# Decoder step on one core: the sample stage moved behind the front, with part of the gates' projection computed between its page transposes

## The chip, the cores and the metric

The kernel runs on one core of a Trainium2 chip. The metric is the device time of one execution in microseconds (us).

## The reference

One layer of a hybrid decoder, all in float32, over 1024 prompt rows and 64 sample rows (8 sequences of 8 new tokens, each with 4096 past positions). Cut to what matters here:

```python
h = rmsnorm(x, norm_g); z = h @ w_in          # 1088 rows, 5120 columns: q, k, v of both branches, then 2048 of gates
gate = sigmoid(g + b_gate)
o_a = dilated_mixture(qa, ...)                # windows (128, 1), (512, 4), (2048, 16)
o_b = stick_breaking_block(qb, ...)           # a[t,s] = sigmoid(z) * prod(1 - sigmoid(z')) over the keys between
m = gate[0] * (o_a @ w_proj_a) + gate[1] * (o_b @ w_proj_b)
x = x + m @ w_o; x = x + conv_ffn(rmsnorm(x)) # then the last norm
```

For a sample row the keys of the stick-breaking branch come from a paged pool through a page table (32 pages of 128 positions for each sequence, 256 KB a page), those of the dilated branch from three window caches. The caches, shifted by the 8 new rows, are outputs as well.

## The kernel before

`program` (L2319) runs five stages one after the other. Each ends in a barrier of all engines; every engine has a hand-written order of work, and semaphores join them.

**Front** (`front_stage`, L146). Row tiles are normed, transposed and split into a high and a low part (`hT_hi`, `hT_lo`), and every product is three fp32r passes. Six column blocks of 512 of `w_in` are projected for nine row tiles each (`project`, L443, matmuls at L469; the ninth tile, of 64 rows, takes a short form at L457) and stored to the scratch `zs`. Then come the gates: 16 blocks of 128 columns, computed transposed, each of 24 weight pairs by three row chunks of 364, 364 and 360 (`transposed_product`, L495, matmuls at L499), a Sigmoid, and a store to `gs`. GpSimd (POOL) loads the weights into two buffers (L248) and after each of its last eight loads issues one 4 MB cache copy (L249).

**Dilated** (`prompt_dilated_stage`, L555) and **stick** (`prompt_stick_stage`, L853) compute the prompt's two branches. Both leave `oT` in the scratch `oTd` at their end. The stick stage's SyncE (SP) and POOL queues also load the pages of the first two sample steps and POOL issues the 16 smaller cache copies.

**Sample** (`sample_stage`, L1113). 24 steps: for each of the 8 sequences two stick steps of 16 pages and one window step of 13 tiles (4 + 4 + 4 + 1). The 16 tiles of a step are four groups. SP loads groups 0 and 1, POOL groups 2 and 3 (`load_pages`, L1090): a page is one DMA of 256 KB at an index read from the table, a window group is one DMA of up to 1 MB. There are four places of a whole step each, so the wait is on the step four before:

```python
if k >= SLOTS:                                   # SLOTS = 4
    eng.wait_ge(consumed, k - SLOTS + 1)         # consumed counts finished values(k)
```

TensorE (PE) goes through `turn(k + 1)` (L1471, the transposes of the keys at L1480: eight of 128x128 for each group, four to each of two PSUM banks, which ScalarE (ACT) and VectorE (DVE) move away, L1213 and L1215), `carry(k)`, `turn_weights(k)` (L1547), `scores(k + 1)` (L1493, or L1498 to L1510 for a window step) and `values(k)` (L1557), and then for some steps `turn_out`. `new_rows` and `new_sums` come before step 0. `move`, `suffix_sums` and `weights` follow in fixed order on DVE.

**Tail** (`tail_stage`, L1623): output projections, gates, norm and feed-forward.

Of the kernel before, what the change touches and what calls it, by code (L numbers as in the profile page):

```python
# [20 lines left out]
P = 128  # L21
# [30 lines left out]
FRONT = 2 * CHUNK  # L52

# [92 lines left out]
def front_stage(nc, K, a, o, hT_hi, hT_lo, zs, gs, copied):  # L146


    with stage(nc, "fr") as s:
        w_in, b_gate = a["w_in"], a["b_gate"]  # L150
        XS = 3
        work = s.sb("work", [P, XS * D])
        xt = work[:, 0:XS * D].rearrange("p (u d) -> p u d", u=XS)
        xn = K["lead"][:, :].rearrange("p (u d) -> p u d", u=2)
        gt = work[:, 0:2 * ROWS].rearrange("p (u r) -> p u r", u=2)
        gain = s.sb("gain", [P, D])
        ss, var, std, r, t1, t2, rstd = (s.sb(n, [P, RT]) for n in ("ss", "var", "std", "r", "t1", "t2", "rstd"))
        cos_t, sin_t = s.sb("cos", [P, RT * HD]), s.sb("sin", [P, RT * HD])
        raw = s.sb("raw", [P, 2, KD, WCH])
        w_hi, w_lo = s.sb("w_hi", [P, 2, KD, WCH], F32R), s.sb("w_lo", [P, 2, KD, WCH], F32R)  # L160
        zt = s.sb("zt", [P, 3, WCH])
        ra, rb = s.sb("ra", [P, WCH]), s.sb("rb", [P, WCH])
        bg = s.sb("bg", [P, 2 * D // P])
        h_new = s.sb("h_new", [P, KD, SROWS])
# [3 lines left out]
        gbank = [ps[:, 0:1536], ps[:, 1536:3072]]  # L168
        x_in, gain_in, rope_in, bg_in = [s.sem(f"x_in{i}") for i in range(XS)], s.sem("gain_in"), s.sem("rope_in"), s.sem("bg_in")
        first_in, raw_in = [s.sem(f"first_in{i}") for i in range(4)], [s.sem(f"raw_in{i}") for i in range(2)]  # L170
# [6 lines left out]
        g_ready, g_done = s.sem("g_ready"), s.sem("g_done")  # L177
        g_stored = [s.sem(f"g_stored{i}") for i in range(2)]
        PLAIN, ROPED, NG = 3, 3, 2 * D // WCH
        NZ = PLAIN + ROPED  # L180
        NCH = NZ + NG
        column = [(ROPED + p) * WCH for p in range(PLAIN)] + [p * WCH for p in range(ROPED)] + [(NZ + p) * WCH for p in range(NG)]
# [3 lines left out]
        def stored(p, t):  # L186

            return (64 if t % 3 == QT % 3 else 48) * p + 16 * (t // 3)
# [3 lines left out]
        def _(sp):  # L192
# [14 lines left out]
            sp.dma_start(sin_t[:, :], a["sin"]).then_inc(rope_in, 16)  # L207
            load_x(3)
            load_x(4)
            for p in range(NZ):  # L210
                for t in range(RT):
                    if p == 0 and t + 5 < RT:
                        load_x(t + 5)
                    if p < PLAIN:
                        sp.wait_ge(copy_done, p * RT + t + 1)
                    else:
                        sp.wait_ge(rope_done, (p - PLAIN) * RT + t + 1)
                    if t < QT:
                        sp.dma_start(zs[t * P:t * P + P, column[p]:column[p] + WCH], zt[:, t % 3, :]).then_inc(z_stored[t % 3], 16)
                    for h in range(2 if t == QT else 0):  # L220
                        c0 = column[p] + h * HC
                        sp.dma_start(zs[SEQ:ROWS, c0:c0 + HC], zt[h * SROWS:(h + 1) * SROWS, t % 3, 0:HC]).then_inc(z_stored[t % 3], 16)
            for g in range(4 * NG):
                if g == 4:
                    sp.wait_ge(tp_ready, RT)
                    for i in range(3):
                        sp.wait_ge(z_stored[i], stored(NZ, i))
                    for i, c in enumerate((QA, KA)):
                        sp.dma_start(K["lead"][:, i * D:(i + 1) * D].rearrange("p (t c) -> p t c", t=4),
                                     zs[0:4 * P, c:c + 256].rearrange("(t p) c -> p t c", p=P)).then_inc(K["lead_in"], 16)  # L230
                sp.wait_ge(g_done, 2 * g + 2)
                sp.dma_start(gs[g], gt[:, g % 2, :]).then_inc(g_stored[g % 2], 16)
            for i in range(3):
                sp.wait_ge(z_stored[i], stored(NZ, i))
            for i in range(2):
                sp.wait_ge(g_stored[i], 16 * (D // P))

        @block.gpsimd
        def _(pool):
            for i in range(4):  # L240
                pool.dma_start(raw[:, 0, 2 * i:2 * i + 2, :], w_view[:, 2 * i:2 * i + 2, column[0]:column[0] + WCH]).then_inc(first_in[i], 16)
            pool.dma_start(bg[:, :], b_gate).then_inc(bg_in, 16)
            pool.dma_start(raw[:, 1, :, :], w_view[:, :, column[1]:column[1] + WCH]).then_inc(raw_in[1], 16)
            for p in range(2, NCH):
                pool.wait_ge(lo_done, 4 + p - 2)
                if p - 2 < NZ:
                    pool.wait_ge(z_ready, (p - 1) * RT)
                pool.dma_start(raw[:, p % 2, :, :], w_view[:, :, column[p]:column[p] + WCH]).then_inc(raw_in[p % 2], 16)  # L248
                pool.dma_start(o["s3"][p - 2, 0:WINDOWS[2] - NS, :], a["cache3"][p - 2, NS:WINDOWS[2], :]).then_inc(copied, 16)  # L249

        @block.scalar
        def _(act):
# [11 lines left out]
            def h_head(t):  # L264
                n, u = rows_of(t), t % 2
                act.wait_ge(tp_ready, t + 1)
# [3 lines left out]
                act.activation(hT_hi[:, :, t * P:t * P + n],  # L270
# [3 lines left out]
            def first_head(i):  # L274
                act.wait_ge(first_in[i], 16)
                act.activation(w_hi[:, 0, 2 * i:2 * i + 2, :], raw[:, 0, 2 * i:2 * i + 2, :], ACT.Copy).then_inc(hi_done, 1)

            def head(p):
                act.wait_ge(raw_in[p % 2], 16 * ((p + 1) // 2 if p % 2 else p // 2))
                act.activation(w_hi[:, p % 2, :, :], raw[:, p % 2, :, :], ACT.Copy).then_inc(hi_done, 1)  # L280

            def copy(p, t):
                c = HC if t == QT else WCH
                act.wait_ge(z_ready, p * RT + t + 1)
                if p * 3 + t // 3:
                    act.wait_ge(z_stored[t % 3], stored(p, t))
                act.activation(zt[:, t % 3, 0:c], zbank[t % 3][:, 0:c], ACT.Copy).then_inc(copy_done, 1)
# [25 lines left out]
            for p in range(1, PLAIN):  # L313
                for t in range(RT):
                    copy(p, t)
                    if t == 4:
                        head(p + 1)
            for p in range(PLAIN, NZ + 1):
                act.wait_ge(z_ready, p * RT)
                head(p + 1)  # L320
            act.wait_ge(bg_in, 16)
            for c in range(NG):
                for j in range(4):
                    g = c * 4 + j
                    act.wait_ge(g_ready, g + 1)
                    if g >= 2:
                        act.wait_ge(g_stored[g % 2], 16 * (g // 2))
                    act.activation(pieces(gt[:, g % 2, 0:FRONT]), front(gbank[g % 2]), ACT.Sigmoid,
                                   bias=bg[:, g:g + 1]).then_inc(g_done, 1)
                    act.activation(gt[:, g % 2, FRONT:ROWS], back(gbank[g % 2]), ACT.Sigmoid,  # L330
                                   bias=bg[:, g:g + 1]).then_inc(g_done, 1)
# [2073 lines left out]
```

## Time and profile before

| | |
|---|---|
| median of 3 runs | 2073.17 us (2069.66 to 2075.06) |
| profiled execution, first to last instruction | 2072.7 us |
| PE busy | 1904.4 us (92%) |
| DVE, ACT, POOL busy | 995.9, 591.6, 116.1 us |
| DMA | 274.09 MB, mean 132 GB/s |
| front | 0 to 515.3 us, of it the gates from 317.0 |
| dilated, stick | 515.3 to 642.4, to 781.9 |
| sample | 781.9 to about 1084 |
| tail | the rest |

The span is 0.5 us below the median of the runs. A stage's limits are the first instructions behind the barriers. The strings of the profile's second part cut the span into 40 slices of 51.8 us, a digit being a tenth of busy share, or of the full clock for PEclk.

### The profile page before, as it was taken

The page shows a single profiled execution, that of the slowest core. Times are in us where ns is not written, and L with a number is a line of the kernel's source. Part 1 is how long each engine was busy: PE and PEld are TensorE (multiplying, and loading weights), DVE is VectorE, ACT ScalarE, POOL GpSimd, SP SyncE. Part 2 cuts the span into 40 slices and gives each one's busy share as a digit, 9 for nine tenths or more (in the row PEclk, how much of TensorE's full clock was granted, in tenths as well). Part 3 has the DMA queues.
Part 4 walks back from the last instruction along what each step waited for, and adds up shares of the span by engine and source line. Part 5 has one row for each costly group of instructions (what it writes and reads, how often), then busy time and mean ns, then how long its engine had stood idle before and what let it go on. Part 6 is the DMA issues. An engine that isn't in the chain of part 4 may idle for free. (4 is left out here: it accounts for less than half of the span.)

```text
span 2072.7 us, 31712 instructions
## 1 busy us (share of the span) xinstructions
PE 1904.4 (92%) x11702; PEld 1612.2 (78%) x11702; DVE 995.9 (48%) x1976; ACT 591.6 (29%) x982; POOL 116.1 (6%) x210
## 2 busy tenths in 40 slices
PE   7999999998787767888877999999999999999996
PEld 6777779998455444565647889999999999999995
DVE  5213441000573854555548455465555546555547
ACT  4221001111854752333323133221231122123113
POOL 0000000000001101232200001000000000000000
PEclk9999999999787877999988999999999999999998
DMA  5444449311715706999945514221021022102102
GB/s 214 170 165 165 170 170 343 125 54 52 174 14 179 254 1 237 341 344 349 335 181 191 189 37 132 62 61 34 26 61 40 21 60 61 37 23 61 41 11 105
DMA packets 134911, 274.09 MB, mean 132 GB/s; under 512 B 23625, under 2 KB 76506, under 8 KB 130778
## 3 DMA queue, kind: packets, MB, share of 16 engines
q1 hardware_dynamic: 113434, 154.33, 22.5%
q0 software_dynamic: 21376, 118.38, 16.1%
q8 instruction: 68, 1.11, 0.2%
q14 instruction: 33, 0.27, 0.0%
HBM read 243.24 MB, written 78.97 MB: 155 GB/s over the span
## 5 line engine op out<-in xcount | busy, mean ns | idle before, releaser
L2032 DVE TENSOR_TENSOR tl_x<-tl_x,tl_ps 128x512 f32<-128x512 f32 (+1 forms) x198 | 135.0, 686 | 195.6 <-PE tl_ps L2247 192.7
L499 PE MATMUL tl_ps<-tl_T_lo,tl_up_hi 128*128 128x364 f32 (+1 forms) x1008 | 222.3, 329 | 0.0
L499 PE MATMUL tl_ps<-tl_T_hi,tl_up_lo 128*128 128x364 f32 (+1 forms) x1008 | 222.3, 329 | 0.0
L499 PE MATMUL tl_ps<-tl_T_hi,tl_up_hi 128*128 128x364 f32 (+1 forms) x1008 | 222.2, 329 | 0.0
L499 PEld LDWEIGHTS tl_ps<-tl_T_hi,tl_up_hi 128*128 128x128 f32 x1008 | 174.9, 188 | 1.4
L499 PEld LDWEIGHTS tl_ps<-tl_T_hi,tl_up_lo 128*128 128x128 f32 x1008 | 174.8, 188 | 0.0
L499 PEld LDWEIGHTS tl_ps<-tl_T_lo,tl_up_hi 128*128 128x128 f32 x1008 | 174.7, 188 | 0.0
L469 PE MATMUL fr_ps<-fr_w_hi,h_hi 128*128 128x512 f32 x384 | 153.9, 401 | 2.6 <-DVE h_lo L365 2.6
L469 PE MATMUL fr_ps<-fr_w_lo,h_hi 128*128 128x512 f32 x384 | 152.5, 397 | 0.0
L469 PE MATMUL fr_ps<-fr_w_hi,h_lo 128*128 128x512 f32 x384 | 152.4, 397 | 0.0
L2247 PE MATMUL tl_ps<-tl_dn_lo,tl_f_hi 128*128 128x512 f32 x360 | 140.3, 390 | 0.0
L2247 PE MATMUL tl_ps<-tl_dn_hi,tl_f_hi 128*128 128x512 f32 x360 | 140.2, 390 | 0.0
L2247 PE MATMUL tl_ps<-tl_dn_hi,tl_f_lo 128*128 128x512 f32 x360 | 140.2, 389 | 0.0
L376 DVE TENSOR_TENSOR fr_w_lo<-fr_raw,fr_w_hi 128x4096 fp32r<-128x4096 f32 x9 | 39.8, 4424 | 172.2 <-ACT fr_w_hi L280 172.1
L1822 ACT ACTIVATE tl_c<-tl_ps,tl_cb,tl_cw 128x728 f32<-128x728 f32 x43 | 41.3, 960 | 248.4 <-PE tl_ps L499 240.8
L1835 ACT ACTIVATE tl_f_hi<-tl_c 128x1088 fp32r<-128x1088 f32 x21 | 23.4, 1115 | 294.2 <-DVE tl_c L2022 294.2
L1215 DVE COPY pg_kt<-sm_tbank 128x512 f32<-128x512 f32 x96 | 63.1, 657 | 63.9 <-PE sm_tbank L1480 63.4
L469 PEld LDWEIGHTS fr_ps<-fr_w_hi,h_hi 128*128 128x128 f32 x384 | 72.7, 189 | 21.9 <-DVE h_lo L365 3.0
L703 DVE CUSTOM_DVE_ANT_0 pd_pr<-pd_sbank,pd_mask 128x128 f32<-128x128 f32 (+1 forms) x96 | 29.9, 349 | 122.9 <-PE pd_sbank L795 122.3
L469 PEld LDWEIGHTS fr_ps<-fr_w_hi,h_lo 128*128 128x128 f32 x384 | 72.6, 189 | 17.6
L499 PE MATMUL fr_ps<-h_hi,fr_w_lo 128*128 128x364 f32 (+1 forms) x384 | 86.2, 332 | 0.0
L469 PEld LDWEIGHTS fr_ps<-fr_w_lo,h_hi 128*128 128x128 f32 x384 | 72.6, 189 | 16.9
(300 smaller groups left out, 3428.7 us busy)
## 6 DMA issues: line engine op xcount, KB each, us to landing
out_s<-in_cache POOLq DMA_DIRECT2D x8, 4080.0 KB, 20.4
all_lead<-in_w_up SPq DMA_DIRECT2D x44, 512.0 KB, 4.6
fr_raw<-in_w_in POOLq DMA_DIRECT2D x9, 2048.0 KB, 8.8
pg_pages<-in_pool SPq DMA_DIRECT2D x64, 256.0 KB, 4.4
pg_pages<-in_pool POOLq DMA_DIRECT2D x64, 256.0 KB, 4.6
sm_pages<-in_pool POOLq DMA_DIRECT2D x64, 256.0 KB, 4.8
sm_pages<-in_pool SPq DMA_DIRECT2D x64, 256.0 KB, 4.7
zs<-fr_zt SPq DMA_DIRECT2D x48, 256.0 KB, 2.0
```

Of the source, the lines that this page charges most:

```text
L376: dve.tensor_tensor(w_lo[:, p % 2, :, :], raw[:, p % 2, :, :], w_hi[:, p % 2, :, :].bitcast(F32), ALU.subtract).then_inc(lo_done, 1)
L469: last = pe.matmul(zbank[t % 3], h[:, k, t * P:t * P + P], w[:, p % 2, k, :], start=(m == 0), stop=(m == 3 * KD - 1))
L499: last = pe.matmul(out[:, n * 512:n * 512 + b - a], lhs, rhs[:, a:b], start=(i == 0), stop=(i == len(pairs) - 1))
L703: dve.tensor_tensor_reduce(out=pr[:, hp, at[u] + h * wide:at[u] + h * wide + wide], in0=sbank[:, bank:bank + wide], in1=mask[:, m0:m0 + wi ...
L1215: eng.tensor_copy(dst, src).then_inc(moved[1], 1)
L1822: act.activation(pieces(c[:, k, 0:FRONT]), front(u), ACT.Identity, bias=cb[:, ds(j + k * FT, 1)], scale=cw[:, 2, ds(j + k * FT, 1)]).then_ ...
L1835: act.activation(f_hi[:, u, :], c[:, 1, :], ACT.Copy).then_inc(f_hi_done, 1)
L2032: dve.tensor_tensor(x, x, banks[m % len(banks)][0:n, :], ALU.add).then_inc(added, 1)
L2247: last = pe.matmul(dps[0:n, k * 512:k * 512 + 512], x, w[:, k * 512:k * 512 + 512], start=(q == 0), stop=(q == 5))
```

## The change

The order of the stages becomes front, sample, dilated, stick, tail.

- **Gates.** The front computes them for rows 640 to 1087 alone (448 columns, one matmul for each weight pair, 16 blocks), with weights of 128 columns from the ACT queue through three buffers. Rows 0 to 639 are done in the sample stage as 32 products of 24 matmuls of 320 columns, cut into 96 pieces of 8. Four pieces stand before step 0, one behind each group of `turn(k)` for k from 1. ACT takes exp(-(x + b)) of each product and DVE adds 1 and takes the reciprocal; ACT loads and halves the weights' high part, DVE the low part.
- **Pages.** Ten slots of one group (8 KB a partition) instead of four places of one step. The first ten groups are loaded in the front, after the last projection.
- **Front.** One weight buffer for the projections instead of two, the 64-row tile first in each block from the second on, and in full form in the first. Only five of the eight 4 MB copies are issued here; the other three go to POOL in the dilated stage, behind its loads.
- **Stick.** Its page loads go. The loads of `w_proj` and of the dilated `oT`, which stood at the end of the sample stage, are issued here, and its own `oT` stays in SBUF, so its store at the end goes.
- **Sample, the rest.** The values of the new rows go through two small buffers, `left` shares `soft`, the store of the sample's `oT` at the end goes, and the loads for the dilated stage's lead move here.

The diff, cut to its core:

```diff
+LATE = 640
+EARLY = ROWS - LATE
+PIECE = LATE // 2
+RING = 10
...
             pool.dma_start(bg[:, :], b_gate).then_inc(bg_in, 16)
-            for p in range(2, NCH):
-                pool.wait_ge(lo_done, 4 + p - 2)
+            for p in range(1, NZ):
+                pool.wait_ge(lo_done, 4 + p - 1)
...
+            pool.wait_ge(z_ready, NZ * RT)
+            pool.wait_ge(tp_ready, RT)
+            pool.wait_ge(K["table_in"], 16)
+            for k in range(2):
+                for g in (2, 3):
+                    load_pages(pool, K, a, k, g)
...
+            for q in range(NGATE):
+                pe.wait_ge(g_lo_done, q + 1)
+                if q >= 2:
+                    pe.wait_ge(g_done, q - 1)
+                m = 0
+                for k in range(KD):
+                    for w, h in three_passes(g_hi[q % 3], g_lo[q % 3], hB_hi, hB_lo):
+                        last = pe.matmul(gbank[q % 2], w[:, k, :], h[:, k, :], start=(m == 0), stop=(m == 3 * KD - 1))
+                        m += 1
+                last.then_inc(g_ready, 1)
...
+def ring_slot(k, g):
+    return (4 * k + g) % RING
+
+
+def load_pages(eng, K, a, k, g, consumed=None):
+    i, slot, b = 4 * k + g, ring_slot(k, g), k // 3
+    if i >= RING:
+        eng.wait_ge(consumed, (i - RING) // 4 + 1)
+    dst, landed = K["slots"][slot], K["page_in"][k % 3][g]
...
+            for k in range(3, STEPS):
...
+                store_gates(k - 3)
+                load_pages(sp, K, a, k, 0, v_done)
+                load_pages(sp, K, a, k, 1, v_done)
...
         def _(pool):
-            pool.wait_ge(own_in, 64)
-            load_pages(pool, G, a, (2, 3), 2, STEPS, v_done)
+            for k in range(2, STEPS):
+                load_pages(pool, K, a, k, 2, v_done)
+                load_pages(pool, K, a, k, 3, v_done)
...
+            def gate_shares(c):
+                dve.wait_ge(g_exp, c + 1)
+                dve.tensor_scalar(gt[:, c % 2, :], gt[:, c % 2, :], 1.0, None, ALU.add).then_inc(g_one, 1)
+                dve.wait_ge(g_one, c + 1)
+                dve.reciprocal(gt[:, c % 2, :], gt[:, c % 2, :]).then_inc(g_done, 1)
...
                     carried(k)
                     move_weights(k)
+                    gates(k)
...
                     last.then_inc(turned, 1)
+                    if hp and k:
+                        gate_piece(FIRST + (k - 1) * PER + g)
+
+            def gate_piece(i):
...
+                if i % 6 == 0:
+                    pe.wait_ge(g_lo_done, q + 1)
+                if part == 0 and c >= 1:
+                    pe.wait_ge(g_exp, c)
+                for m in range(8 * part, 8 * part + 8):
+                    w, h = three_passes(g_hi[u], g_lo[u], hA_hi, hA_lo)[m % 3]
+                    last = pe.matmul(gbank, w[:, m // 3, :], h[:, m // 3, n * PIECE:n * PIECE + PIECE],
+                                     start=(m == 0), stop=(m == 3 * KD - 1))
...
+            front_stage(nc, K, F, R, a, o, zs, gs, copied)
+            sample_stage(nc, K, F, S, a, zs, gs)
+        prompt_dilated_stage(nc, K, a, zs, scratch["ls"], oTd, lambda pool: copy_caches(pool, a, o, copied, (2,), 5))
         with ExitStack() as c1:
...
+            prompt_stick_stage(nc, K, early, a, zs, oTd, lambda pool: copy_caches(pool, a, o, copied, (0, 1)))
         tail_stage(nc, K, a, o, zs, gs, early)
```

## Rows read from the trace of the kernel before

**Rows 1.** The page's second part, PE's granted clock in 40 slices.
```profile
PEclk9999999999787877999988999999999999999998
```

**Rows 2.** Stretches: us, PE, PEld, DVE, ACT, POOL busy (instructions), clock, DMA share, GB/s.
```profile
318.00:414.00 96.00, 96.00 (x575) 96.00 (x574) 8.85 (x2) 17.94 (x18) 2.85 (x4) 1.00 0.67 250
644.00:700.00 56.00, 42.22 (x260) 27.61 (x260) 43.73 (x77) 36.83 (x81) 16.40 (x32) 0.80 1.00 330
958.00:994.00 36.00, 30.67 (x328) 20.75 (x325) 20.81 (x46) 12.60 (x25) 10.18 (x19) 1.00 0.98 348
```

**Rows 3.** PE's timeline in the sample stage: start, length, line, what it waited for.
```profile
817.84 1.09 PE L1480 MATMUL sm_tbank<-all_ident,sm_pages 128*128 128x128 f32 x8
...
909.19 1.09 PE L1480 MATMUL sm_tbank<-all_ident,sm_pages 128*128 128x128 f32 x8
...
913.44 1.17 PE L1480 MATMUL sm_tbank<-all_ident,sm_pages 128*128 128x128 f32 x8 [0.27 <-ACT pg_kt L1213]
...
917.15 1.94 PE L1557 MATMUL sm_obank<-pg_pages,sm_awT 128*32 128x256 f32 x32
...
1067.89 0.63 PE L1594 MATMUL sm_xbank<-sm_fold,sm_out 128*128 128x32 f32 x4
...
1071.62 3.70 PE L1557 MATMUL sm_obank<-sm_pages,sm_awT 128*32 128x256 f32 x32 [0.31 <-DVE sm_awT L1378]
```

**Rows 4.** Timelines of the SP and POOL queues, page loads of one step.
```profile
910.22 22.88 SPq L1102 DMA_DIRECT2D pg_pages<-in_pool  x16
...
910.71 0.54 POOL L1102 DMA_DIRECT2D pg_pages<-in_pool  x1 [9.49 <-issue]
...
921.44 0.54 POOL L1102 DMA_DIRECT2D pg_pages<-in_pool  x1 [0.99 <-issue]
```

**Rows 5.** DMA of 780 to 1090 us and one tile: KB each, us from issue to landing.
```profile
sm_pages<-in_pool POOLq DMA_DIRECT2D x64, 256.0 KB, 4.8
sm_pages<-in_cache POOLq DMA_DIRECT2D x4, 1024.0 KB, 12.3
DMA to landing us min/median/max: 2.7/4.5/13.4
```

**Rows 6.** Timeline at the projections' end and at the front's end.
```profile
309.66 0.40 PE L469 MATMUL fr_ps<-fr_w_lo,h_hi 128*128 128x512 f32 x1
309.89 0.39 PE L469 MATMUL fr_ps<-fr_w_hi,h_lo 128*128 128x512 f32 x1
...
312.31 3.67 PE L457 MATMUL fr_ps<-fr_raw,fr_h_new 128*64 128x256 f32 x32
...
317.03 0.73 PE L499 MATMUL fr_ps<-h_hi,fr_w_hi 128*128 128x364 f32 x3 [1.04 <-issue]
...
510.15 0.87 ACT L328 ACTIVATE fr_work<-fr_ps,fr_bg 128x728 f32<-128x728 f32 x1 [10.73 <-PE fr_ps L499]
...
515.36 1.94 PE L782 MATMUL pd_tbank<-all_ident,all_lead 128*128 128x128 f32 x8 [5.25 <-PEq L143]
```

**Rows 7.** DMA issues, the page (first three), then 318 to 414 us alone.
```profile
out_s<-in_cache POOLq DMA_DIRECT2D x8, 4080.0 KB, 20.4
all_lead<-in_w_up SPq DMA_DIRECT2D x44, 512.0 KB, 4.6
fr_raw<-in_w_in POOLq DMA_DIRECT2D x9, 2048.0 KB, 8.8
...
fr_raw<-in_w_in POOLq DMA_DIRECT2D x2, 2048.0 KB, 27.7
```

**Rows 8.** Reciprocals of two sizes on DVE: ns min/median/max, starts.
```profile
L730 DVE RECIPROCAL pd_least<-pd_total x2: 452/452/453, 574.7 to 608.8; 128x48 f32<-128x48 f32 x2
L1402 DVE RECIPROCAL sm_parts<-sm_xbank x8: 346/347/357, 869.5 to 1080.8; 128x32 f32<-128x32 f32 x8
```

**Rows 9.** A wait of the dilated stage, and the stick stage's last store.
```profile
DVE pd_top L718 <- DMA pd_every<-ls: 6.9, 2, 5.2
...
oTd<-ps_oT SPq DMA_DIRECT2D x1, 1024.0 KB, 3.9
```

More of the change, by code:

```diff
@@ L210, in _ @@
             for p in range(NZ):
-                for t in range(RT):
+                for i in range(RT):
+                    t = tile_at(p, i)
                     if p == 0 and t + 5 < RT:
@@ L221, in _ @@
+                    for h in range(2 if t == QT and p else 0):
                         c0 = column[p] + h * HC
[L222 to L232, printed above, removed]
+                        sp.dma_start(zs[SEQ:ROWS, c0:c0 + HC], zt[h * SROWS:(h + 1) * SROWS, i % 3, 0:HC]).then_inc(z_stored[i % 3], 16)
@@ L514, in pieces, with copy_caches @@
     return row.rearrange("p (n r) -> p n r", r=CHUNK)
-def copy_caches(pool, a, o, copied, groups):
+def copy_caches(pool, a, o, copied, groups, first=0):
     for g in groups:
         w = WINDOWS[g]
-        for b in range(NB):
+        for b in range(first, NB):
             pool.dma_start(o[f"s{g + 1}"][b, 0:w - NS, :], a[f"cache{g + 1}"][b, NS:w, :]).then_inc(copied, 16)
@@ L1144, in sample_stage @@
-        small_in, own_in, vnew_in = (s.sem(n) for n in ("small_in", "own_in", "vnew_in"))
+        kt = K["kt"]
+        rows = kt[0:SROWS].rearrange("p u x c -> p (u x c)")
+        (bias, bias_z, fold, after, same, mask, odds, soft, suffix, awT, nbias, factor, mx, nm, den, share, peak, top, tops4, parts,
+         out, qpad, new_kT, new_sp, new_aw, new_v, bias4, bias_c, own, own01, new_z, new_ex, spread, total, vnew, no_bg) = (S[n] for n in (
+             "bias", "bias_z", "fold", "after", "same", "mask", "odds", "soft", "suffix", "awT", "nbias", "factor", "mx", "nm", "den",
+             "share", "peak", "top", "tops4", "parts", "out", "qpad", "new_kT", "new_sp", "new_aw", "new_v", "bias4", "bias_c", "own",
+             "own01", "new_z", "new_ex", "spread", "total", "vnew", "no_bg"))
@@ L1263, in _ @@
                     if more:
-                        for e in range(0, 8, 2):
-                            move(act, k + 1, e)
+                        for g in range(4):
+                            move(act, k + 1, 2 * g)
+                            gates(k, g)
+                        gate_heads(k)
                     act.wait_ge(peak_done, b + 1)
@@ L1431, in _ @@
                     if more:
-                        for e in range(1, 8, 2):
-                            move(dve, k + 1, e)
+                        move(dve, k + 1, 1)
+                        move(dve, k + 1, 3)
                     if k >= 5:
                         place_shared(k // 3 - 1)
+                    if more:
+                        move(dve, k + 1, 5)
+                        move(dve, k + 1, 7)
                     read_out(k - 1)
@@ L1439, in _ @@
                     peaks(k)
+                    gates(k)
             place(NB - 1)
@@ L1521, in carry @@
                     pe.wait_ge(peak_done, k // 3)
+                if k >= 4 and k % 3 == 1:
+                    pe.wait_ge(x_done, 8 * (k // 3 - 1) + 4)
                 late = m % 2 == 0
-                last = pe.matmul(ybank[:, 128:129], after[:, :], suffix[:, m % 2, 0:1], start=True, stop=late)
+                last = pe.matmul(ybank[:, CARRY:CARRY + 1], after[:, :], suffix[:, m % 2, 0:1], start=True, stop=late)
                 if not late:
-                    last = pe.matmul(ybank[:, 128:129], same[:, :], suffix[:, (m - 1) % 2, 0:1], start=False, stop=True)
+                    last = pe.matmul(ybank[:, CARRY:CARRY + 1], same[:, :], suffix[:, (m - 1) % 2, 0:1], start=False, stop=True)
                 last.then_inc(carry_ready, 1)
@@ L2316, in _, with words @@
             last_down()
+def words(store, sizes):
+    return {name: store.sb(name, [P, *shape], dt) for name, shape, dt in sizes}
 def program(nc, a, o, scratch):
@@ L2330, in program @@
         K["lead"] = s.sb("lead", [P, 2 * D])
[L2331 to L2346 removed]
+        K["o_new"] = s.sb("o_new", [P, 4, SROWS])
```

524 lines of the change are left out of this document (314 added, 210 removed).

## The prediction

> **What bounds the kernel now.** I read the page's parts first, then the busy time by stretches, then the timelines of the stages that the change touches. In the front and the tail PE is never idle, and in the gates' stretch the weight loads are at 96.00 of 96.00 us too [rows 2]. The sample stage looks different: PE is busy for 30.7 of 36 us, the clock is full, and the DMA share is 0.98 at 348 GB/s [rows 1, 2]. In its timeline a group of eight transposes comes every (913.44 - 909.19) / 3 = 1.42 us, of which PE works about 0.86 (eight at 0.107) and waits some 0.3 for ACT or DVE to free the bank [rows 3]. Those gaps are what the gate pieces are to fill. No wait of PE in these rows names a DMA, because four places of a whole step let the queues run ahead. From the end of values(0) (817.84) to the end of values(22) (1067.89) lie 22 steps in 250.1 us, 11.4 each [rows 3].
>
> I call V the end of a values(k). All sums are made against the span, 2072.7 us; the median of the runs is 0.5 above it, which I leave out.
>
> **Front: 104 us less.** A matmul of 512 columns comes every 0.233 us (309.66 to 309.89) [rows 6], one of 363 every 96.0 / 575 = 0.167 [rows 2]: 0.456 ns a column in both, so 448 columns cost 0.204. Before, the gates ran from 317.03 to 510.15 [rows 6]. After, the first block's short tile of 3.67 us becomes a full one of 24 x 0.233 = 5.6, plus 1.9, and the wait of 1.04 before the gates goes: they start at 312.31 + 3.67 + 1.9 = 317.9 and take 16 x 24 x 0.204 = 78.3, to 396.2. The single weight buffer costs nothing: a load lands in 8.8 us [rows 7] while a block takes 8 x 24 x 0.233 + 3.7 = 48; without that cover it would be 9 plus the split each time. A product's weights (512 KB in pieces of 128 columns, like the feed-forward's, which land in 4.6 [rows 7]) have about 6 us from issue to need. But ten groups of pages are loaded just then: 16 DMAs on POOL, about 24 us at 1.53 each. Under such load another weight DMA took 27.7 instead of 8.8 [rows 7], three times, so 14 instead of 4.6. I add one late spell of 10 us (0 to 15). From the last gate to the next stage were 5.2 [rows 6], now 4.6 for the smaller Sigmoid. Front's end: 396.2 + 10 + 4.6 = 411 against 515.4.
>
> **Sample stage, the pieces.** A piece is 8 matmuls of 320 columns: at 0.146 each 1.17 us; if the weight load is the floor, at 0.167, 1.33. I take 1.2. Three of the four of a step stand where PE waits for the banks: a group becomes 0.86 + 1.2 = 2.06 instead of 1.42, plus 0.64; the fourth adds 1.2 less 0.2 of wait. Sum 3.0 a step, if nothing else were late.
>
> **Sample stage, the ring.** This decides. The load of step k's groups 2 and 3 waits for (4k + 2 - 10) // 4 + 1 = k - 1 finished values, that is for values(k - 2), and the next thing that PE does is turn(k). Groups 0 and 1 are released one step earlier. So the POOL queue may ask for half a step's pages only when PE begins to use that step. How long that takes is in the trace: after V = 909.2, SP issued at 910.22 and POOL at 910.71, 1.5 us later, and POOL's eight pages went out between 910.71 and 921.44, one each 1.53 us [rows 4]. A page lands 4.8 after issue (lowest 2.7) [rows 5]. As SP, which fetches two groups of the following step at the same time, is done first, I take 3.7. The last page lands at V + 1.5 + 7 x 1.53 + 3.7 = V + 15.9, and that of group 2 at V + 1.5 + 4.6 + 4.8 = 10.9. PE, having turned groups 0 and 1 by V + 4, stands until then. From the start of a stick step's last group to the end of values took 917.15 + 1.94 - 913.44 = 5.6 [rows 3]; with the piece instead of the bank's wait 6.5.
>
> With stalls the clock will not stay full. In the first half of the stick stage, where PE was busy for 42 of 56 us, the mean was 0.80 [rows 2], and here it works 4 x 0.86 for the transposes, 4.7 for the rest and 4.8 for the pieces, 13 of some 23. I divide by 0.78: 8.3. A step with pages then takes 15.9 + 8.3 = 24.2. A window step asks POOL for 1.25 MB in two DMAs beside SP's pages. Those of 1 MB landed in 12.3 [rows 5]; half of 348 GB/s gives 7.4 and a latency of 1 to 2. I take V + 10 (6.5 to 13.8); behind it come group 2, a piece, a short group, a piece, and the rest, 8.3 / 0.78 = 10.6, so 20.6. Of the 22 steps 14 are of the first kind and 8 of the second: 14 x 24.2 + 8 x 20.6 = 503.6, that is 253.5 more than the 250.1 before.
>
> The Trainium skill, in "TensorE: Matmul & The Clock Gate", part on the oscillation, says that waits for a DMA throttle the array again on every tile of a loop. The rows agree that the clock is lost in stages with waits, but there it was a part and not all of the time; by the rule every chain behind a stall would be at the low level, which is the third rival below.
>
> DVE's added work hides in the same stall: its reciprocal costs (452 - 346) / 16 = 6.6 ns an element [rows 8], so 2.3 us for 320, and with the addition and the low part of weights some 4 us a step ahead of exponents(k + 1). The third transposes of turn then come about 3 later, at V + 5, still before V + 10.9. Without the stall those 3 would show.
>
> **The rest of the sample stage.** Before values(0): four pieces and the pieces of turn(1), half of them at a low clock, and two weight halves on DVE: plus 9 (5 to 15). At the end the store of `oT` goes: minus 2.
>
> **Dilated: plus 10.** Three copies of 4 MB behind POOL's loads fill the DMA for 3 x 20.4 = 61 us [rows 7] of a stage of 127. DVE already waits 5.2 for the small exchange of the log sums [rows 9], two trips through memory. At three times the latency this is 10 more; if only the early rows were hidden, 0; if all row loads were late as well, 30.
>
> **Stick: minus 4.** Its last store of 1 MB took 3.9 with everybody waiting [rows 9]. The loads that move in run beside 135 us of other work; uncovered, their 3 MB at 348 GB/s would be 9. Its page loads, 24 us of two queues, were hidden and give nothing. The tail is unchanged.
>
> **Sum.** 2072.7 - 104 + 253.5 + 9 - 2 + 10 - 4 = 2235. By the bounds: pages at 2.7, windows at 6.5 and a full clock make the steps 21.4 and 14.8, plus 168, and with -114, 5, -2, 0, -6 it is 2124; pages at 4.8, windows at 13.8 and the clock at 0.78 make 25.3 and 24.4, plus 299, and with -99, 15, -2, 30, 0 it is 2316. Slowest and fastest parts don't come together, so 2124 to 2316 is this case's own range.
>
> **The rivals.**
>
> 1. *The pieces fill the gaps and the pages are in time: faster.* The place is the wait of turn(k) for group 2. It decides if group 2's pages land by V + 4 and group 3's by V + 6. Then a step takes 11.4 + 3.0 and 22 steps cost 66 more: 2072.7 - 104 + 66 + 9 - 2 + 10 - 4 = 2048. For it speaks that no PE wait named a DMA; against it that POOL needs 10.7 us between its first and eighth issue alone [rows 4].
> 2. *The pages are in time, but DVE isn't.* Its 3 us a step show: 2048 + 66 = 2114. It needs the same thing as the first.
> 3. *The clock is at 1.2 GHz behind every stall.* values took 3.70 instead of 1.94 at the stage's end [rows 3]; twice 6.5 and 8.3 gives steps of 28.9 and 26.6, 22 of them 617, 367 more than before: 2349. For it speaks the stall of 7 us in each step; against it the 0.80 of the stick stage [rows 2].
> 4. *The move pays for its stalls*, by some cover that I don't see: about 2073.
>
> **How the numbers follow.** Chances: the forecast 0.74, rival 1 0.07, rival 2 0.05, rival 3 0.12, rival 4 0.02. The range from 2115 to 2345 holds nearly all of the forecast's case and the edges of rivals 2 and 3. A measurement of this kernel tells about 0.3% from no change, 6 us; by that, faster 0.07, same 0.02, slower 0.91.
>
> **What would show it.** Right: the front ends near 411; in the sample stage PE's transposes wait for a DMA of pages for 5 to 7 us before group 2 and some 3 before group 3; the distance of two V is about 24 in page steps and 20 in window steps; the DMA rate falls to some 190 GB/s; the stage takes about 555 us; PE's clock there is between 0.7 and 0.9; DVE waits longer for the log sums in the dilated stage. Wrong: PE's waits in turn(k) name ACT or DVE and the stage ends under 400 us long (rivals 1 and 2), or the clock is 0.5 for most of it (rival 3). A front that ends later than 425 would mean that weights are the gates' bound.

## The result, and the profile after

| | before | after |
|---|---|---|
| median of 4 runs each | 2074.11 us (2069.66 to 2075.63) | 2235.49 us (2230.54 to 2237.37) |
| ratio | | 1.078, 95% interval 1.0762 to 1.0797 |
| profiled execution, first to last instruction | 2072.7 us | 2234.0 us |
| mean granted clock of PE | 0.959 | 0.926 |

The change makes the kernel slower by 161 us, and the forecast was 2235. That its sum meets the time to the microsecond is luck, as the stages show: errors of 10 to 33 us cancel. Each boundary is the first PE instruction behind a barrier, or the first product of the tail.

| stretch | before | after | difference | forecast |
|---|---|---|---|---|
| front | 515.4 | 422.8 | -92.6 | -104 |
| dilated | 127.1 | 156.6 | +29.5 | +10 |
| sample, stick and the tail's start | 450.9 | 676.2 | +225.3 | +256.5 |
| rest of the tail | 979.4 | 978.4 | -1.0 | 0 |

The page of the changed kernel, first the line of the span, then PE's busy digits and the clock's. The row [rows 1] has its answer in the last line: the low digits, once mostly in slices 11 to 16, now begin at slice 7, in the gates, and run through the sample, dilated and stick stages to slice 23.

```profile
span 2234.0 us, 31956 instructions
...
PE   6999996777777787873876699999999999999997
...
PEclk9999998888988887886887899999999999999998
```

The stretches of the gates, of the sample steps, of the dilated and the stick stage (columns as in [rows 2]):

```profile
318.00:414.00 96.00, 78.53 (x373) 71.16 (x372) 17.97 (x17) 24.47 (x29) 8.62 (x16) 0.91 0.73 233
480.00:955.00 475.00, 355.65 (x3020) 284.22 (x3008) 225.88 (x387) 108.08 (x205) 67.55 (x126) 0.84 0.59 198
955.00:1112.00 157.00, 96.05 (x772) 61.23 (x772) 66.60 (x366) 81.35 (x273) 7.89 (x12) 0.82 0.52 148
1112.00:1252.00 140.00, 96.34 (x624) 64.21 (x624) 94.77 (x132) 87.45 (x149) 7.67 (x16) 0.78 0.32 114
```

In the first, PE was busy for all of 96 us before and is now idle for 17.5. In the second the DMA moves 198 GB/s where the sample stage of before showed 348 in its densest part [rows 2]: nobody is short of bandwidth, and yet PE waits for pages. The list of waits for 410 to 970 us (us in total, times, longest) names them:

```profile
PEld sm_tbank L1626 <- DMA sm_slot<-in_pool: 71.9, 24, 6.8
PE sm_tbank L1626 <- DMA sm_slot<-in_pool: 64.4, 23, 6.5
```

Before, no such row existed. Now PE waits for pages 26 times for 76.9 us in all, three of these times for a group that lies in the tile `all_lead`. The step below stands against [rows 3] (start, length, line, what PE waited for); it has the longest of the 26 waits. V, the end of the last values, is 572.05, where the next transposes start:

```profile
572.05 1.09 PE L1626 MATMUL sm_tbank<-all_ident,sm_slot 128*128 128x128 f32 x8
575.75 0.63 PE L1626 MATMUL sm_tbank<-all_ident,sm_slot 128*128 128x128 f32 x4 [1.43 <-ACT sm_kt L1297]
577.01 0.66 PE L1626 MATMUL sm_tbank<-all_ident,sm_slot 128*128 128x128 f32 x4 [0.64 <-DVE sm_kt L1299]
585.37 1.97 PE L1626 MATMUL sm_tbank<-all_ident,sm_slot 128*128 128x128 f32 x8 [6.53 <-DMA sm_slot<-in_pool]
...
588.74 0.47 PE L1644 MATMUL sm_gbank<-fs_hA_hi,fs_g_hi 128*128 128x320 f32 x1
589.00 0.47 PE L1644 MATMUL sm_gbank<-fs_hA_lo,fs_g_hi 128*128 128x320 f32 x1
589.56 1.09 PE L1626 MATMUL sm_tbank<-all_ident,sm_slot 128*128 128x128 f32 x8
```

The cause is on the POOL queue in the same microseconds, the row that answers to [rows 4]:

```profile
573.52 0.54 POOL L1154 DMA_DIRECT2D sm_slot<-in_pool  x1 [13.29 <-issue]
575.03 0.54 POOL L1154 DMA_DIRECT2D sm_slot<-in_pool  x1 [0.97 <-issue]
...
584.08 0.54 POOL L1154 DMA_DIRECT2D sm_slot<-in_pool  x1 [0.97 <-issue]
```

POOL's first page is asked for at V + 1.5, its eighth at V + 12.0. PE stands idle from 578.8 to 585.37, that is until V + 13.3. Then the eight transposes take 1.97 instead of 1.09 and the gate matmuls come every 0.267 us instead of 0.147: PE has fallen to 1.2 GHz in the wait. By 589.56 it is back at 2.4. The Trainium skill ("TensorE: Matmul & The Clock Gate", part on the oscillation) has every pass behind a wait for a DMA start throttled again. The trace agrees in part. Behind each of the 15 waits for pages of 2.6 to 6.5 us PE worked at 1.2 GHz, for another 3 to 6 us, and then at 2.4 again; behind the eight of 0.6 to 1.8 us it worked at 2.4 at once. Nor need it be a DMA: behind a wait of 2.16 us for ACT at 746.60, eight transposes took 1.94.

Over 22 steps, values(0) to values(22) now take 470.6 us instead of 250.0. The 14 intervals with pages ahead average 25.0 us (forecast 24.2), the 8 with a window average 15.1 (forecast 20.6).

The page steps are of two kinds, seven of each. In the one shown, SP loads two windows of 1 MB while POOL loads pages: the long wait stands before group 2 (mean end V + 12.3), group 3 is in when PE turns to it, and the step takes 23.1 us. In the other kind SP loads pages too: PE waits before both groups, in five of the seven steps shortly before group 2 and long before group 3 (mean end V + 17.1), and the step takes 26.9. One of these, with V = 741.6:

```profile
751.54 1.09 PE L1626 MATMUL sm_tbank<-all_ident,sm_slot 128*128 128x128 f32 x8 [1.10 <-DMA sm_slot<-in_pool]
758.18 1.97 PE L1626 MATMUL sm_tbank<-all_ident,sm_slot 128*128 128x128 f32 x8 [4.37 <-DMA sm_slot<-in_pool]
```

### The profile page after: what moved, and what is told of

It is laid out like the page before. It is cut to its first block and busy times, and to the rows that moved or that the text cites. A ratio compares the mean times of both kernels' runs of the same rounds, so it can differ in the third digit from the quotient of the medians.

```text
span 2234.0 us, 31956 instructions
## 1 busy us (share of the span) xinstructions
PE 1930.6 (86%) x11694; PEld 1637.8 (73%) x11694; DVE 1092.1 (49%) x2069; ACT 611.8 (27%) x1026; POOL 112.3 (5%) x206
## 5 line engine op out<-in xcount | busy, mean ns | idle before, releaser
L1626 PE MATMUL sm_tbank<-all_ident,sm_slot 128*128 128x128 f32 x648 | 107.4, 312 | 105.5 <-DMA sm_slot<-in_pool 64.4
L1626 PEld LDWEIGHTS sm_tbank<-all_ident,sm_slot 128*128 128x128 f32 x648 | 84.9, 161 | 124.4 <-DMA sm_slot<-in_pool 71.9
L1299 DVE COPY sm_kt<-sm_tbank 128x512 f32<-128x512 f32 x96 | 63.0, 656 | 178.9 <-PE sm_tbank L1626 178.5
L1297 ACT ACTIVATE sm_kt<-sm_tbank 128x512 f32<-128x512 f32 x96 | 54.3, 566 | 170.7 <-PE sm_tbank L1626 170.7
L516 PE MATMUL fr_ps<-fr_w_hi,fs_hA_hi 128*128 128x512 f32 x240 | 96.2, 401 | 2.9 <-DVE fs_hA_lo L402 2.9
L516 PE MATMUL fr_ps<-fr_w_lo,fs_hA_hi 128*128 128x512 f32 x240 | 94.9, 395 | 0.0
L1644 PE MATMUL sm_gbank<-fs_hA_hi,fs_g_hi 128*128 128x320 f32 x256 | 94.1, 368 | 0.7 <-ACT fs_gt L1314 0.7
L516 PE MATMUL fr_ps<-fr_w_hi,fs_hA_lo 128*128 128x512 f32 x240 | 94.2, 393 | 0.0
L1644 PE MATMUL sm_gbank<-fs_hA_lo,fs_g_hi 128*128 128x320 f32 x256 | 93.5, 365 | 0.0
L1644 PE MATMUL sm_gbank<-fs_hA_hi,fs_g_lo 128*128 128x320 f32 x256 | 92.8, 362 | 0.0
```

Of the source, the lines that this page charges most:

```text
L516: last = pe.matmul(zbank[i % 3][0:rows, :], h[:, k, r0:r0 + rows], w[:, p % 2, k, :], start=(m == 0), stop=(m == 3 * KD - 1))
L1297: eng.activation(dst, src, ACT.Copy).then_inc(moved[0], 1)
L1299: eng.tensor_copy(dst, src).then_inc(moved[1], 1)
L1626: last = pe.transpose(tbank[:, hp * 512 + j * P:hp * 512 + j * P + P], page(k, 4 * g + j)[:, hp * P:hp * P + P], K["ident"][:, :])
L1644: last = pe.matmul(gbank, w[:, m // 3, :], h[:, m // 3, n * PIECE:n * PIECE + PIECE], start=(m == 0), stop=(m == 3 * KD - 1))
```

## The experiments

**The theory (R):** the step is set by the ring's release, one step before its use, and by POOL's 1.53 us a page behind it. **Its rivals:** bandwidth or PE's added work (W), and DVE's added work. Besides these, three small terms were open: the copies in the dilated stage, the weights in the front, and what bounds a step once no page is late. All kernels below are edits of the changed kernel. Experiments 1 to 6 are one run each, and runs of one kernel lie up to 13 us apart (experiment 9), so nothing is read from differences of a few us. The kernel before ran on the same chips, at 2074 to 2077.

**1. The two queues take alternate groups** (the edit in words).

```diff
-  SP: groups 0, 1 of each step      POOL: groups 2, 3
+  SP: groups 0, 2 of each step      POOL: groups 1, 3
```

> Groups 0 and 2 on SP, 1 and 3 on POOL, so that the eight pages that are asked for when the step begins go out on two queues instead of one. Theory R (the ring's late release and POOL's 1.53 us a page set the step): group 3's last page is the fourth on its queue instead of the eighth, landing at about V + 11 instead of V + 16; page steps fall from 24.9 to about 20, window steps stay at 15, the time falls by some 14 x 4.9 = 65 us to 2170. Theory W (the gates' added work on PE and DVE sets the step): nothing changes, 2234 within 5.

Measured 2185.27 (span 2183.6), page steps 21.3, window steps 15.7. The waits for pages fell from 76.9 us to 42.1, of which the first row has 34.6 and a row of `all_lead` 7.5:

```profile
PE sm_tbank L1626 <- DMA sm_slot<-in_pool: 34.6, 13, 7.9
PE sm_tbank L1626 <- ACT sm_kt L1297: 28.3, 18, 2.8
```

Not a byte less was moved, and 50 us went. Bandwidth is not it. The gain was 15 us short of what theory R had expected, with these 42 us of waits left.

**2. No gates in the sample stage.** The pieces, their powers and shares and the weight halves are left out, so that the gates of rows 0 to 639 are not computed at all.

```diff
-                    if hp and k:
-                        gate_piece(FIRST + (k - 1) * PER + g)
...
-                    gates(k)
```

> The gates of rows 0 to 639 are left out of the sample stage: no pieces on PE, no powers and weight halves on ACT, no shares on DVE; the stores stay and the tail reads what they hold. R: only what stood behind the last page goes, so page steps go from 24.9 to about 22 and window steps from 15.1 to 12, and the time to about 2165. W: steps go back to 11.4 as before the change, about 2015.

Measured 2230.42 (span 2228.8), page steps 24.4 and window steps 15.8. The stretch of the steps and the pages' wait:

```profile
480.00:940.00 460.00, 273.16 (x2278) 183.37 (x2276) 139.43 (x304) 82.07 (x161) 66.95 (x125) 0.72 0.55 188
...
PE sm_tbank L1611 <- DMA sm_slot<-in_pool: 136.4, 25, 9.5
```

Of the 96 pieces all 768 matmuls disappear, with the work on ACT and DVE that belongs to them, and the 22 steps take 467.7 us for 470.6. This is the strongest result of the study: W falls, since the steps had the gates' work for nothing. The sample stage is 16 us shorter in all, most of it before values(0) (36.0 for 45.6) and behind the last steps, and the whole kernel 5. Theory R had expected a gain of 70, and was wrong in size: PE reaches group 2 earlier and simply waits longer, and the mean clock is 0.72, so that what is left takes longer.

**3. A quarter of the page loads.** In the sample stage only the first page of each group is loaded, so that three quarters of the keys and values are old ones; the work of PE, DVE and ACT stays.

```diff
-        with eng.Fori(0, 4) as j:
+        with eng.Fori(0, 4 if consumed is None else 1) as j:
```

> Of the four pages of a group only the first is loaded in the sample stage (the ten groups of the front are whole), all work on the engines stays. R: the waits for pages go, and a step costs what PE and DVE need: 14.4 if DVE's share hides (time about 2080), up to 17.5 if its 3 us show (about 2150). W: 2234 within 5.

Measured 2132.55, page steps 17.3. This is what a step costs when pages are nearly always in time, and it is the step of the prediction's second rival (11.4 + 3.0 + 3). The waits that are left name ACT and DVE:

```profile
PE sm_tbank L1626 <- ACT sm_kt L1297: 29.3, 18, 2.8
PE sm_tbank L1626 <- DVE sm_kt L1299: 9.5, 14, 0.8
PE sm_tbank L1626 <- DMA sm_slot<-in_pool: 7.8, 6, 2.2
```

**4. The late release and POOL's issues, each alone and together.** An eleventh slot fits into the room of buffers that only the new rows' sums use; it is first loaded behind values(0). With it group 2 is released a step earlier. The other edit has SP and POOL ask for two pages each of every group.

```diff
-RING = 10
+RING = 11
...
-        with eng.Fori(0, 4) as j:
+        with eng.Fori(0, 2) as j:
-            eng.dma_start(dst[:, ds(j, 1), :], ...
+            eng.dma_start(dst[:, ds(j + 2 * half, 1), :], ...
```

Both together:

> An eleventh slot (in the room of tiles that only the first sums of the new rows use), so that only group 3 is released when its step begins, and both queues take two pages of every group. Theory R: group 3 lands near V + 8 while PE comes to it at about V + 7; the steps fall to what they were with a quarter of the pages, 17.3 for pages and 15.1 for windows, and the time to 2234 - 104 = 2130, perhaps 10 more. If the DMA's rate is the bound after all (4.2 MB a page step at 348 GB/s is 12.1 us): also no wait. If some other release holds the pages: 21 a step as with the split queues, 2185.

The queues alone:

> The eleven-slot kernel did two things at once. This one does only the second: ten slots as in the changed kernel, but SP and POOL each ask for two pages of every group. Theory R (release plus issue time): groups 2 and 3 are still released at V, but each queue has four pages to ask for instead of POOL eight, so the last page of group 3 is issued at V + 1.5 + 3 x 1.53 = V + 6.1 and lands at about V + 10.9; with 7 for the rest a page step is 18, against 25.0 measured for the change and 16.8 for both edits: 14 x 7 less, about 2137. Rival Q (the late release alone decides): page steps stay near 25, 2230. Rival I (POOL's issue time alone decides): 16.8, no wait for pages left, 2129.

The slot alone:

> Only the first of the two edits: an eleventh slot, the queues as in the changed kernel (POOL asks for groups 2 and 3). Theory R: group 2 is now released a whole step earlier and only group 3 at V; its four pages are issued by V + 6.1 and land at V + 10.9, so again about 18 for a page step, waits for pages only before group 3, about 2137. Rival Q (late release alone decides): with group 3 still released at V, 23 or more, above 2205. Rival I (POOL's issue time alone decides, eight pages whatever the release): 25, 2235.

| | time | page steps | values(0) to (22) |
|---|---|---|---|
| changed kernel | 2235.49 | 25.0 | 470.6 |
| queues alone | 2170.55 | 19.9 | 402.7 |
| slot alone | 2145.99 | 18.9 | 384.9 |
| both | 2128.69 | 16.8 | 360.4 |

Neither rival of the last two expectations holds: either edit takes more than half of what both take, neither takes all. The forecast of 18 a step was low both times, by 1.9 and 0.9, and the time was 34 and 9 us above the 2137 expected. The slot alone leaves waits for pages, the long ones before group 3. With both, no wait of PE in the sample stage names a DMA of pages any more. Two waits of 4.3 us together read "issue", and they are late pages too (experiment 8 shows how that is seen). The DMA moves 261 GB/s at a clock of 0.96. The first two lines are of the slot alone, from 423 to 880 us, then the stretch of both edits:

```profile
PE sm_tbank L1626 <- DMA sm_slot<-in_pool: 25.2, 11, 4.5
PE sm_tbank L1626 <- ACT sm_kt L1297: 29.4, 18, 2.8
...
480.00:840.00 360.00, 317.10 (x3068) 254.63 (x3066) 225.09 (x379) 109.03 (x209) 64.56 (x120) 0.96 0.78 261
```

**5. The three 4 MB copies in the stick stage.**

```diff
-  prompt_dilated_stage(..., lambda pool: copy_caches(pool, a, o, copied, (2,), 5))
+  prompt_dilated_stage(..., lambda pool: None)
```

(with the same copies ahead of the stick stage's own)

> The three 4 MB copies are issued in the stick stage instead of the dilated one. If they held up the dilated stage's small exchange of log sums and its value rows: that stage falls from 156.6 to about 127 and the time to about 2205, the stick stage longer by 0 to 5. If the stage's position or the clock made it longer: no change.

Measured 2210.28 (span 2208.7). The dilated stage takes 125.8 us, as before the change, and the stick stage keeps its 142.8. The row of the log sums in the changed kernel, then in this one, which answers to [rows 9]:

```profile
DVE pd_top L766 <- DMA pd_every<-ls: 38.6, 2, 33.5
```

```profile
DVE pd_top L766 <- DMA pd_every<-ls: 6.3, 2, 5.1
```

The row names the exchange of the log sums, but its own transfers, of 2 to 12 KB, were quick: in the changed kernel all 32 landed 1.5 to 6.2 us after they were asked for. They were asked for late. Ahead of them on SP's queue stand six loads of value rows of 256 and 512 KB, and these were what the copies held up. SP's queue in the changed kernel, the landing of all eight loads of value rows (min/median/max), and the same two rows without the copies in this stage:

```profile
970.35 53.69 SPq L655 DMA_DIRECT2D pd_vrow<-zs  x6
1025.02 7.27 SPq L670 DMA_DIRECT2D ls<-pd_lse  x8
DMA to landing us min/median/max: 9.2/35.2/55.1
```

```profile
975.15 13.69 SPq L655 DMA_DIRECT2D pd_vrow<-zs  x6
DMA to landing us min/median/max: 10.3/15.4/18.9
```

The last copy landed at 1024.2, and the first store of the log sums was asked for at 1025.02. In the kernel before, issuing the six loads took SP 13.75 us. The time fell by 25 us, less than the 31 of the stage, because the 22 steps, whose code is the same, took 476.7 us in this run for 470.6.

**6. The first pages behind the 12th gate block.**

```diff
+            sp.wait_ge(g_done, 12)
...
+            pool.wait_ge(g_done, 12)
```

> The ten groups of the front are asked for after the twelfth gate block instead of after the last projection, so that no page runs beside the early weight loads. If the 15 us wait of PE in the gates is contention of those loads: the front ends near 408 instead of 422.7 and the time is 14 lower, about 2220. If the weights are simply late by their own chain of load, two halves and product: the wait stays and the time is 2234 or, with pages late at the sample stage's start, more.

Measured 2232.90 (span 2231.3). The waits of PE in the front, first in the changed kernel and then here:

```profile
PE fr_ps L537 <- DVE fs_g_lo L419: 16.6, 3, 14.9
PE sm_tbank L1597 <- PEq L150: 6.2, 1, 6.2
```

```profile
PE sm_tbank L1599 <- PEq L150: 21.2, 1, 21.2
PE fr_ps L539 <- DVE fs_g_lo L421: 1.7, 1, 1.7
```

The gates are free of weights that come late, and end 18 us earlier, but the barrier behind them now costs 21.2 us for 6.2 (the PEq row), so that the next stage begins at 420.0 for 422.8. The expected gain of 14 us did not come. ACT's timeline says why: its last Sigmoid waited 12.8 us for a store of gates, and the barrier for the store behind it, another 12. The pages delay the transfers that run beside them, weights at one place and stores at the other: a 512 KB load of weights landed in 4.4 us in the median and 22.7 at most in the changed kernel.

**7. All together.** Eleven slots, both queues, the copies moved, the pages late.

> The eleventh slot with halved groups, the copies in the stick stage and the late first pages together. If the three effects add up: 2234 - 104 - 25 - 14 = 2091, still above the kernel before (2074), because a step of 17.3 and 15.1 in place of 11.4 costs 117 and the front gives back 107 at most.

Measured 2089.01 (2086.90 to 2096.03, 4 runs), ratio 1.008 (1.0052 to 1.0107): still slower than before. The expected sum is met, although the later start of the page loads, counted with 14 us, had given 2.6 alone. DVE is busy for 219.07 of 350 us (450 to 800), and what PE waits for now are the moves of the turned keys, 28.5 us for ACT's and 10.5 for DVE's.

**8. The shares on ACT.** As 7, but 1 / (1 + e) is taken as exp(-ln(1 + e)) on ACT, at the end of a step's work.

```diff
-                dve.tensor_scalar(gt[:, c % 2, :], gt[:, c % 2, :], 1.0, None, ALU.add).then_inc(g_one, 1)
-                dve.reciprocal(gt[:, c % 2, :], gt[:, c % 2, :]).then_inc(g_done, 1)
+                act.activation(gt[:, c % 2, :], gt[:, c % 2, :], ACT.Ln, bias=1.0).then_inc(g_one, 1)
+                act.activation(gt[:, c % 2, :], gt[:, c % 2, :], ACT.Exp, scale=-1.0).then_inc(g_done, 1)
```

> As the one before, with the shares taken on ACT as exp(-ln(1 + e)) at the end of a step instead of 1 + e and the reciprocal on DVE. If DVE's 2.5 us for each product ahead of the next exponents are what lifts a page step from 14.4 to 17.3: page steps fall to about 15, 14 x 2.5 = 35 us less, about 2056, below the kernel before. If the pieces on PE do it: 2091, no change.

Measured 2071.85 (2064.35 to 2076.08, 10 runs), ratio 0.9987 (0.9971 to 1.0003): level with the kernel before. The stretch of the steps, and two groups that follow each other on PE:

```profile
450.00:800.00 350.00, 316.09 (x3039) 256.71 (x3039) 161.88 (x317) 140.73 (x275) 68.11 (x127) 0.97 0.82 277
...
607.01 1.07 PE L1631 MATMUL sm_tbank<-all_ident,sm_slot 128*128 128x128 f32 x8
...
609.10 1.03 PE L1631 MATMUL sm_tbank<-all_ident,sm_slot 128*128 128x128 f32 x8
...
PE sm_tbank L1631 <- issue: 22.4, 13, 5.1
PE sm_tbank L1631 <- DVE sm_kt L1300: 5.9, 8, 0.8
```

DVE's share falls to 161.88 of 350, PE's waits for the moves from 39 us (ACT and DVE rows) to 7, and a group takes 2.09 us, against the 2.06 that the prediction had for rival 1. Values(0) to (22) take 346.0. The time is 16 us above what was expected, and there is one row of that size. It says "issue", the name of a wait for which the profile shows no releaser. Each group is now joined by two semaphores, one for each queue, and in the run with the queues alone, where pages must have been late, it too reads 27.1 us of "issue" and 3.3 of DMA. The landings in the trace settle it: each of the 13 waits ends 0.1 us after a page that POOL had asked for landed, and so do the 12 "issue" waits of the run with the queues alone. The longest of the 13: POOL's last page of a group, its landing, and PE:

```profile
639.22 0.54 POOL L1154 DMA_DIRECT2D sm_slot<-in_pool  x1 [1.20 <-issue]
DMA to landing us min/median/max: 8.0/8.0/8.0
647.30 1.09 PE L1631 MATMUL sm_tbank<-all_ident,sm_slot 128*128 128x128 f32 x4 [5.05 <-issue]
```

So with faster steps the pages are late again, by 22 us in all.

**9. Where the first pages go, once more.** As 8, with the pages at their place ahead of the gates, and behind the 6th gate block.

> This is the previous kernel (eleven slots, both queues on every group, copies moved, shares on ACT) with the page prefetch back at its place of the changed kernel, ahead of the gates. Theory S (the late prefetch only moved a loss from the gates' weights to the start of the sample stage): the gates wait again for weights (some 15 us in one piece), the first values starts near 466 as in the changed kernel instead of 460, and the time is about 2078. Rival T (the late prefetch helped only because of the old ring, and with two queues on each group the first weights now come in time): no wait in the gates and the first values near 450, 2060.

> The same kernel with the prefetch behind the 6th gate block instead of the 12th, so its issue runs beside the second half of the gates and ends about 29 us earlier. Theory S: the first weights are in, so no long wait there; the issues end near 372, well before the gates' end near 402; the 19 us between the last gate and the stage's first matmul shrink to about 6; first values near 447, time about 2058 to 2062, which is faster than the kernel before by more than 0.3%. Rival C (contention is the same wherever the pages are loaded, it only moves to the later weights): a wait of 10 to 15 us in the second half of the gates and no gain, about 2071.

| | time | runs | ratio to before | sample stage begins |
|---|---|---|---|---|
| ahead of the gates | 2074.98 | 10 | 1.0003 (0.9989 to 1.0017) | 424.99 |
| behind the 6th | 2073.22 | 12 | 0.9993 (0.9978 to 1.0008) | 423.08 |
| behind the 12th (8) | 2071.85 | 10 | 0.9987 (0.9971 to 1.0003) | 420.46 |

Ahead of the gates theory S holds, with one wait of 18.8 us for weights. Behind the 6th block it is rival C that does: the wait moved to the later weights. The rows of these two runs, ahead of the gates first:

```profile
PE fr_ps L535 <- DVE fs_g_lo L417: 18.8, 1, 18.8
...
349.00:375.00 26.00, 18.91 (x94) 17.19 (x92) 3.67 (x3) 5.22 (x7) 8.55 (x16) 0.96 0.99 342
...
PE fr_ps L537 <- DVE fs_g_lo L419: 10.4, 1, 10.4
```

By an estimate from this row the DMA is full for as long as 32 pages and two windows take, 10.5 MB at 342 GB/s or 31 us, wherever these stand, and the gates' weights and stores run beside them. In the old order the first pages were loaded in the stick stage, where the prediction found them hidden. No version beat the kernel before by more than the measurement can tell.

## Why the prediction was right, and where its terms were not

**The time: met by luck. The direction and its cause were not luck.** Against the sum the steps came out 33 us too short, the dilated stage 19.5 too long and the front 11.4 too long; the rest is within 2.

**The ring: right.** Its main step, that groups 2 and 3 are released when PE begins to use the step and that POOL needs 1.53 us a page from there, is what experiments 1, 2 and 4 show, each from another side. Experiment 2 excludes the gates' work on PE, ACT and DVE as the cause, experiment 1 the bytes, and the two halves of experiment 4 remove a part each of release and issue.

**A page step: 24.2 said, 25.0 measured, by other parts.** Group 2 was to land at V + 10.9 and group 3 at V + 15.9, with 8.3 behind it. Where SP loads pages too, this is the order of things: POOL's fourth page landed at V + 10.5 in the mean and its eighth at V + 17.1, but 9.8 us followed, and the step took 26.9. Where SP loads windows, the term that failed is the landing of 4.8: the fourth page was asked for at V + 5.9 and was 6.4 us on its way (7.3 in the step shown), to V + 12.3. The sum had only pages beside pages. Group 3 then cost no further wait, 10.8 us followed, and the step took 23.1. The half clock was put over the whole chain as a divisor of 0.78. The trace has it for 3 to 6 us behind the long waits; over all steps the clock was 0.84.

**A window step: 20.6 said, 15.1 measured.** This is the worst term, 8 x 5.5 = 44 us too much. "I take V + 10" was a landing of 12.3 from a queue with four places ahead [rows 5], that is, from a DMA 98% busy. Here the DMA moved 198 GB/s, and POOL's windows landed 5.2 us after they were asked for (the median, 7.1 at most), which is V + 5.4 to V + 7.4, about the bound of 6.5 that the prediction named and did not take. The wait itself was the error: in the eight window steps PE waited for a window twice, 1.5 us and 0.4, and the clock was full in all of them. Over 14 page steps the error was 11 the other way, so the steps came out at 470.6 for 503.6.

```profile
sm_slot<-in_cache POOLq DMA_DIRECT2D x6, 1024.0 KB, 5.2
...
603.50 1.09 PE L1626 MATMUL sm_tbank<-all_ident,sm_slot 128*128 128x128 f32 x8 [1.54 <-DMA sm_slot<-in_cache]
```

**Dilated: 10 said, 29.5 measured.** The prediction had the right row [rows 9] and the wrong transfer behind it. It put three times the latency on the exchange of the log sums, and that exchange stayed as quick as it was. The step that failed is the loads of value rows, which the term held at nothing: behind the copies they landed in 35.2 us for 15.6 (medians, the second of the kernel before), SP was occupied with issuing them for 53.7 us for 13.75, and the exchange stands behind them on SP's queue. That is the case of the prediction's upper bound, "if all row loads were late as well, 30". Experiment 5 takes the whole term away.

**Front: 104 said, 92.6 measured.** The gates ran from 317.7 to 416.5, 98.8 us for a forecast of 78.3 and 10 of late weights. The late weights cost 17.4 of waits and, by what is left, some 3 of clock. The barrier behind them took 6.2 for 4.6. The dearest was one load, and experiments 6 and 9 show that the page loads beside it are the cause: without them the waits for weights are 1.7.

```profile
ACT fs_g_hi L317 <- DMA fs_g_raw<-in_w_in: 19.1, 4, 13.6
```

**The small terms held.** From the stage's start to values(0) 9.6 more (9 said), and what is left of the sum behind values(22) -4.9 (-6 said).

**DVE: as said.** Its work, up to 3.7 us in a step (a low part 1.22, the addition 0.32, the reciprocal 2.15), stood ahead of the exponents and was hidden by the stall. Experiment 3 took the stall away and it showed: 17.3, the step of rival 2. Rival 1's step of 14.4 needed both the pages in time and DVE free of the shares, and with DVE free, in experiment 8, 11 of the 14 page steps took 13.8 to 16.0; the three of 16.9 to 19.8 are those with the longest waits for a page, 2.5 to 5.1 us.

**What the order could have brought.** The prediction did not ask for the ceiling, which a row of before gives. From 790 to 1070 us PE was busy for all but 37.6:

```profile
790.00:1070.00 280.00, 242.40 (x2519) 164.57 (x2517) 154.50 (x329) 95.88 (x187) 67.06 (x125) 0.97 0.90 323
```

96 pieces of 8 matmuls at 0.147 are 113 us of PE. By this estimate only what goes into idle time is gained, at most 38 us, and the first pages beside the gates cost 15 to 20 of that. In experiment 8 the front is 95 us shorter and the steps are 96 longer.

## What to carry to other kernels

Before making a ring of buffers shorter, write down for each load when it is released, how many issues are ahead of it on its queue and when its data are used; here, one slot and a fair split of the queues were worth 107 us and no engine's busy time showed it. A large transfer without a deadline belongs in a stage where no load on the path runs beside it, and what it delays is not only that load but everything that stands behind it on the same queue: the wait that the profile names can be for the last link. And work moved into another stage gains, as an estimate, no more than that stage's idle time on the same engine, which is one row of the busy times by stretches.

## What the runs showed of the hardware that was not expected

- Taking work from PE between two waits did not shorten the page steps much (24.4 for 25.0 us), and the mean clock was 0.72 for 0.84. In the changed kernel PE was at 1.2 GHz behind all waits for pages of 2.6 to 6.5 us, and at 2.4 behind those of 0.6 to 1.8.
- A window of 1 MB on POOL's queue landed in 5.2 us (median) where the DMA moved 198 GB/s, and in 12.3 (median [rows 5]) where it moved 323. The second of SP's two windows, asked for 0.5 us behind the first and beside POOL's pages, took 8.7 to 9.8.
- Behind three copies of 4 MB the loads of value rows landed in 35.2 us (median, 55.1 at most), and in 15.4 (18.9) without them. Issuing six of them took SP 53.7 us for 13.7, so that small transfers behind them on the queue, which land in 2.1 us (median), were asked for late: the exchange's loads began 81 us into the stage instead of 50.
- A reciprocal of 320 elements a partition costs DVE 2.15 us; the logarithm and exponential that replaced it on ACT cost no time that could be seen, because ACT had room (140.73 of 350 us busy with them).
